# Stick-breaking attention and head norms placed by a count of TensorE's k steps; rope tables placed behind the third norm

**Profile.** One profiled execution on the slowest core, in us unless ns is written; L12 is line 12 of the kernel. 1 busy time (PEld: TensorE's weight loads), 2 busy tenths in 40 slices (PEclk: granted clock), 3 DMA queues, 4 the chain that ended last, 5 costly groups with the idle time before them and its releaser, 6 DMA issues.

```text
span 3303.3 us, 27490 instructions
## 1 busy us (share of the span) xinstructions
PE 2675.8 (81%) x9628; PEld 1566.2 (47%) x9628; DVE 1622.8 (49%) x3060; ACT 986.0 (30%) x1796; POOL 1457.4 (44%) x1256
## 2 busy tenths in 40 slices
PE   4888789778898879978999967777778777877778
PEld 2576678556565547754557642222222222222223
DVE  4655654232333243333332177786784478444442
ACT  3543322444454343443324221111111111111111
POOL 1352322222111223311004347777777777777774
PEclk8998899899998989988999989999999999999999
DMA  4322202212100112201013249999999999999997
GB/s 181 114 91 88 92 12 96 64 58 68 35 26 26 45 54 77 64 27 32 20 39 96 77 144 409 409 409 404 409 406 400 409 409 406 405 409 409 409 409 308
DMA packets 183766, 664.52 MB, mean 201 GB/s; under 512 B 20176, under 2 KB 21584, under 8 KB 183504
## 3 DMA queue, kind: packets, MB, share of 16 engines
q0 software_dynamic: 147456, 536.94, 40.9%
q1 hardware_dynamic: 36176, 125.84, 11.6%
HBM read 660.60 MB, written 2.10 MB: 201 GB/s over the span
## 4 chain that ended last, share of the span: by engine, by line
DMA 21%; PE 14%; POOL 8%; DVE 6%; issue 4%; ACT 1%; ACTq 0%; DVEq 0%; POOLq 0%
PE three_banks L899 7%; DMA late_rows<-in_down,p_misc 7%; PE two_banks L899 7%; DMA early_rows<-in_up,p_misc 6%; DMA late_rows<-in_up,p_misc 5%; POOL late_rows L2381 4%; POOL early_rows L2381 4%; DMA early_rows<-in_down,p_misc 3%; DVE late_rows L2309 2%; DVE p_scr L1721 1%; DVE early_rows L2309 1%; DVE p_misc L2275 0%; DMA raw<-in_w_tiles 0%; ACT m_ga L1285 0%; DVE p_misc L2218 0%
## 5 line engine op out<-in xcount | busy, mean ns | idle before, releaser
L2349 POOL TENSOR_TENSOR w_low<-raw,w_high 128x1024 fp32r<-128x1024 f32 (+1 forms) x156 | 384.6, 2466 | 1281.7 <-ACT w_high L1285 1281.5
L899 PE MATMUL three_banks<-late_rows,p_misc 128*128 128x512 f32 x1088 | 537.5, 621 | 164.5 <-DMA late_rows<-in_up,p_misc 127.0
L899 PE MATMUL three_banks<-early_rows,p_misc 128*128 128x512 f32 x960 | 470.6, 618 | 146.0 <-DMA early_rows<-in_up,p_misc 105.5
L899 PE MATMUL two_banks<-x_high,w_high 128*128 128x512 f32 x1168 | 512.3, 439 | 63.2 <-DVE x_low L1721 24.8
L899 PE MATMUL two_banks<-x_low,w_high 128*128 128x512 f32 x1168 | 473.6, 406 | 0.0
L899 PE MATMUL two_banks<-x_high,w_low 128*128 128x512 f32 x1168 | 473.0, 405 | 0.0
L2309 DVE CUSTOM_DVE_ANT_0 late_rows<-late_rows,two_banks 128x1024 f32<-128x1024 f32 x272 | 329.6, 1218 | 225.8 <-DMA late_rows<-in_down,p_misc 225.7
L899 PEld LDWEIGHTS three_banks<-late_rows,p_misc 128*128 128x128 f32 x1088 | 189.1, 191 | 504.6 <-DMA late_rows<-in_up,p_misc 319.2
L2309 DVE CUSTOM_DVE_ANT_0 early_rows<-early_rows,two_banks 128x1024 f32<-128x1024 f32 x240 | 290.9, 1218 | 206.7 <-DMA early_rows<-in_down,p_misc 197.2
L1285 ACT ACTIVATE p_misc<-const,p_misc 128x128 f32<-128x128 f32 x512 | 190.4, 398 | 621.3 <-PE three_banks L899 591.4
L899 PEld LDWEIGHTS three_banks<-early_rows,p_misc 128*128 128x128 f32 x960 | 166.7, 191 | 434.9 <-DMA early_rows<-in_up,p_misc 275.2
(11 more groups left out here) (331 smaller groups left out, 3177.2 us busy)
## 6 DMA issues: line engine op xcount, KB each, us to landing
raw<-in_w_tiles SPq DMA_DIRECT2D x162, 512.0 KB, 3.5
raw<-in_w_ada_T SPq DMA_DIRECT2D x48, 512.0 KB, 4.4
late_rows<-in_down,p_misc POOLq DMA_INDIRECT x272, 14.3
late_rows<-in_up,p_misc POOLq DMA_INDIRECT x272, 14.9
early_rows<-in_down,p_misc POOLq DMA_INDIRECT x240, 13.9
early_rows<-in_up,p_misc POOLq DMA_INDIRECT x240, 14.5
xT<-in_xT SPq DMA_DIRECT2D x1, 2048.0 KB, 11.1
g_q<-in_w_ada_T SPq DMA_DIRECT2D x1, 2048.0 KB, 16.3
```

Of the source, the lines that this page charges most:

```text
L899: return e.matmul(o, l, r, start=start, stop=stop)
L2349: e.tensor_tensor(low, raw_tile(slot, n), high.bitcast(F32), ALU.subtract).then_inc(*pool.done(("weights", m), ("raw_free", slot, use)))
```

**Timings so far.**

| what | value |
|---|---|
| median of 3 runs | 3302.22 us (3299.71 to 3303.17) |
| the profiled execution, its own time | 3305.14 us |
| its span in the trace | 3303.3 us |
| PE busy | 2675.8 us (81%) |
| DVE busy | 1622.8 us (49%) |
| ACT busy | 986.0 us (30%) |
| POOL busy | 1457.4 us (44%) |

**Reference program.**

```python
# second block: keys and values from hk, queries and z from hq
kv = hk @ w_kv
k_sh = _rms(kv[..., :1024].reshape(B, T, 16, 64), k_gain)      # norm of each head
v_sh = kv[..., 1024:]
q = _rms(proj[..., :1024].reshape(B, T, 16, 64), q_gain)       # norm of each head
logits = q @ k^T / 8                                           # 16 heads, causal
log_keep = where(mask, log_sigmoid(-logits), 0)
after = sum(log_keep) - cumsum(log_keep)
wts = where(mask, exp(log_sigmoid(logits) + after), 0)
o = (wts @ v_sh) * silu(z)
x = x + gate * (o @ w_out)
# third block, its start
h3 = rmsnorm(x, norm1_gain)
q = partial_rope(rmsnorm(h3 @ w_q, q_norm_gain), positions)    # cos and sin of the positions
```

**Change tried.**

`Order` gets a clock, which counts k steps of products, and the TensorE work of the attention's parts in the same unit (`WORK`). `until(time)` lets a sequence wait for a reading of that clock. The parts of a stick-breaking head and of a head norm are placed by distances on it; ticks come after every k step of this block (`pace[0] = 1`, back to 2 for its output product). Where only background sequences are left, `alone` moves the clock on by one if a tick laid nothing. The rope tables are laid after `norm_3`, and a head norm of the windowed attention begins one tick later.

```diff
+    WORK = {"stick_logits": 3, "stick_sums": 7.5, "stick_values": 3, "head_square": 1.5}
     def __init__(self):
+        self.clock = 0
     def add(self, kind, *where):
         self.items.append((kind, where))
+        self.clock += where[2] - where[1] if kind == "linear" else self.WORK.get(kind, 0)
+    def until(self, time):
+        while self.clock < time:
+            yield
+    def alone(self):
+        before = len(self.items)
+        self.tick()
+        if len(self.items) == before:
+            self.clock += 1
     def drain(self):
         while self.running:
-            self.tick()
+            self.alone()
...
     linear(D, "o1", delta_out)
     o.drain()
-    pace[0] = 2
+    pace[0] = 1
     o.add("settle", "layer2")
...
         def post(i):
+            yield from o.until(o.clock + 3)
             b = o.bank(lo, hi)
             o.add("head_square", what, i, b)
             yield
             o.add("head_norm", what, i, b)
+            yield from o.until(o.clock + 4)
             seen.add((what, i))
...
         o.add("stick_logits", h, lane, a)
-        yield
+        sent = o.clock
         o.add("stick_scale", h, lane, a)
-        yield
+        yield from o.until(sent + 2)
         o.add("stick_abs", h, lane)
-        yield
+        yield from o.until(sent + 6)
         o.add("stick_ln", h, lane)
-        yield
+        yield from o.until(sent + 8)
         o.add("stick_keep", h, lane)
-        yield
+        yield from o.until(sent + 11)
         b = own()
         o.add("stick_sums", h, lane, b)
+        sent = o.clock
         yield
         o.add("stick_after", h, lane, b)
-        yield
+        yield from o.until(sent + 2)
         o.add("stick_weights", h, lane)
-        yield
+        yield from o.until(sent + 5)
         c = o.that_bank(3 * lane)
         o.add("stick_values", h, lane, c)
+        sent = o.clock
         yield
         o.add("stick_out", h, lane, c)
         seen.add(("stick", h))
+        yield from o.until(sent + 2)
...
     while ("sb_q", KT - 1) not in seen:
-        o.tick()
+        o.alone()
...
+    pace[0] = 2
     linear(D, "o2", sb_out)
     pace[0] = 4
     o.add("settle", "layer3")
-    o.add("rope_tables")
     squares_done(2)
     o.add("norm_3", squares2)
+    o.add("rope_tables")
     def rotated(what):
         def post(i):
+            yield
             b = o.bank(4, 6)
             o.add("head_square", what, i, b)
```

**After the run.** New time over old: 0.986, so faster.

The changed kernel takes 3255.73 us (median of 4 runs, 3252.36 to 3257.56) against 3301.58 us for the kernel before (4 runs): 45.85 us less, a ratio of 0.986 with a 95% interval of 0.9843 to 0.9877. The profiled execution of the changed kernel took 3252.36 us by its own time, its span is 3250.6 us. It was the quickest of the four, so the two spans lie 52.7 us apart. 4.1 us of that were there before the first item that the change moves: the second block's first product, after identical lists, ran 4.1 us earlier. They belong to no part of the change.

A forecast was written before the change was run, and what follows sets the result against it. TensorE was taken to decide, losing time by waiting in its own fixed order. Gains of 50 + 4 + 11.5 - 2 + 1 = 64.5 us gave a forecast of 3239 us, between 3222 and 3264.

The forecast's parts named there:

- TensorE decides here, and loses by waiting: From 690 to 1100 us TensorE is busy 345 of 410 us; 65 us stand idle, 52 in the attention stretch.
- about 50 of 61 us of named waits: TensorE's 61.2 us: 28.7 for VectorE's keep, 7.4 for ScalarE's exp, 25.1 for head norms' s_z; about 50 go.
- part of the lower granted clock would come back: Attention stretch, granted clock 0.92: partial recovery estimated at 4 us of its 252.64 us busy.
- the change removes no work from TensorE: Around the change, TensorE's work was said not to be reduced; no term was given for work made dearer.
- eight k steps between logits and sums: Stick-breaking attention: the change was said to put eight k steps between a head's logits and its sums.
- a pair every 13 k steps: Stick-breaking: a pair of heads starts about every 13 k steps; eight pairs take about 104 of 120 remaining.
- the waits of 7.9 us came where only heads are left: Waits for VectorE's keep: the worst, 7.9 us each, placed where only heads remain and no product fills the gap.
- the price of the tables behind the norm: After the third norm: tables delay the first copies and weight splits of the following product, priced at 2 us.
- Their gain: Tables behind the third norm's root: TensorE's 16.06 us wait falls to near 4.5 us, 11 to 12 less.
- 54 for the block: Head norms and stick-breaking attention: 50 us of waits gone plus 4 us from the clock.
- 10.5 for the third norm and the head norms behind it: Third norm 11.5 us gained, less 2 us for delayed copies and splits, plus 1 us from later head norms.

**Why the forecast was right in direction and range, and its gain 19 us too large.**

The time fell from 3301.58 to 3255.73 us, where 3239 us, between 3222 and 3264, had been forecast. **The cause is the order that the count of k steps gives to the two lanes of stick-breaking and to the head norms: it took 43 us of waits out of TensorE's own sequence.** With this order alone, the rope tables left in their old place, the kernel took 3257.87 us, 43.2 us less than before. Moving the tables alone gave 3301.62 against 3301.03 us: nothing.

**That TensorE decides here, and loses by waiting, was right.** TensorE's busy time from the first query product to the output product is 248.9 us before and 248.6 us after, while the stretch went from 299.8 to 267.4 us. The key head norms in front of it gave 8.5 us more and the output product 1.7 us.

**That about 50 of 61 us of named waits would go was right in size, by a mechanism that was in good part another.** 47 went (61.2 to 14.2 us), 3.9 us of new ones came, 43 net, and the three stretches are 42.6 us shorter.

**That part of the lower granted clock would come back, put at 4 us, was right in direction, and what it gave was paid out again by a cost that the forecast put at nothing.** The mean clock of the stretch rose from 0.91 to 0.97 and the busy time stayed at 249 us. By kind of product (s_flat: sums and values; s_q: logits; the first two lines are the kernel before):

```profile
800.00:1099.80 299.80, 116.86 (x416) 68.64 (x416) 71.82 (x48) 80.03 (x64) 0.91 0.09 28
800.00:1099.80 299.80, 32.24 (x128) 19.90 (x128) 6.57 (x8) 9.75 (x16) 0.91 0.09 28
...
787.30:1054.70 267.40, 111.34 (x416) 65.64 (x416) 70.89 (x48) 82.31 (x64) 0.97 0.10 32
787.30:1054.70 267.40, 40.13 (x128) 23.39 (x128) 5.97 (x8) 9.67 (x16) 0.97 0.10 32
```

Sums and values became cheaper by 5.5 us, the logits dearer by 7.9. Two heads' logits in one run, as the kernel before has them, take less than the same laid apart, at full clock both times:

```profile
924.80 4.03 PE L899 MATMUL three_banks<-s_q,s_k 64*128 64x512 f32 x16
...
853.22 2.42 PE L923 MATMUL three_banks<-s_q,s_k 64*128 64x512 f32 x8
```

That is 4.03 us against twice 2.42; values take 3.93 us in one run against twice 2.37. With the logits of six pairs and the values of eight laid apart, this costs 14 times 0.8, some 11 us, an estimate from these rows; so the higher clock gave back about as much. The forecast said that the change removes no work from TensorE, and had no term for work that it makes dearer.

**That the change puts eight k steps between logits and sums and starts a pair every 13 k steps was wrong, and so was most of the reason given for the gain.** The clock counts the attention's own work too. Counted in the laid list, six of the eight pairs have five k steps (even head) or four (odd head) between logits and sums, the first pair seven and the last eight; the kernel before had ten in seven pairs and none in the last. Pairs start six to nine k steps apart, and all eight take 67, not 104. So there are fewer k steps beside the chain than before, and still the wait for VectorE's keep fell from 28.7 to 7.9 us. What fills the place is the other lane's work on TensorE, which is a matter of how the lanes stand to each other.

In the changed kernel the next even head's logits lie in front of the odd head's values, so one lane's chain on VectorE and ScalarE runs beside the other lane's products, a pair takes 26.5 us from sums to sums, and in it TensorE waits 0.78 us for VectorE's keep and 0.50 us for the head norm's square.

With only the two distances of the head norms taken out, all distances of the attention's parts kept, five of the seven pairs after the first start in step where one had (with seven or eight k steps between logits and sums, more than in the changed kernel), and the kernel took 3301.64 us: as much lost as the whole gain. There the odd lane's logits wait 2.31 us, five times, for the copy that frees their banks, which stands behind the even lane's scale on VectorE; over the logits behind such waits the granted clock reads 0.50 and 0.55 in the two places looked at, the eight products take 3.46 to 4.63 us instead of 2.42 in all five, and the whole stretch costs TensorE 270 us busy instead of 249. That it was not the place of the query squares one run shows: with the squares put back in their old place under the staggered order the kernel took 3261.84 us, 6 us more than the changed one, at an unchanged clock. A run with the squares later and the lanes in step took 3310.69 us, but its waits for the norms stayed (11.1 us after 10.0), so it tells nothing of the squares. That the order of the lanes made the difference is read from the traces and from what is left over; no run changed that order alone. And it is not the start in step by itself: in the kernel before all pairs start in step without a wait for that copy in this stretch; there it is laid in front of the other lane's scale.

**That the waits of 7.9 us came where only heads are left was a misreading, and clearing those pairs was no lever by itself.** 7.9 us is the longest wait, once, in the last pair. One of 7.6 us stands two pairs earlier, with ten k steps of products in front of it:

```profile
1014.17 6.21 PE L899 MATMUL three_banks<-s_flat,const 128*128 128x512 f32 x9 [7.64 <-DVE s_flat L1729]
...
1081.72 10.51 PE L899 MATMUL three_banks<-s_flat,const 128*128 128x512 f32 x36 [7.90 <-DVE s_flat L1729]
```

With ticks after every k step and no distances, no pair is left over, and the kernel took 3315.17 us, 14 us more than before: 27.2 us of waits for s_flat where there had been 28.7.

**The term that was most too small is the price of the tables behind the norm, put at 2 us where the trace has 7 to 9.** Their gain was sized well, 16.06 to 3.98 us of wait (12 foreseen as 11 to 12). But the engine they run on next is the one that serves the first query tile: ScalarE loads a table at 1123.08, waits 3.88 us for VectorE's angles and is free at 1131.83; two copies of weights, the first tile's copy and its square follow, and TensorE waits 7.36 us for them. The stretch behind the norm grew by 7.15 us in the changed kernel, and by 8.7 us with the tables moved alone. The forecast named delayed copies and weight splits, but priced them without a row, and did not count with ScalarE being held through a wait for VectorE. The Trainium skill prices a table load at 1283 ns (ScalarE activation tables: per-element evaluation and per-set limits, What a function is on this engine); the trace agrees with 1.28 us each, so two loads are 2.6 us of the 8.7 us for which the tables hold ScalarE, and its wait of 3.88 us for VectorE is the larger piece.

**What the clock did is told by the trace of the kernel without the two distances of the head norms.** Over one 2.31 us wait it read 0.79, and over the logits behind it 0.50, which is 1.2 GHz; 2.42 us of products became 4.63 us. The Trainium skill (TensorE: Matmul & The Clock Gate, A second HAM failure mode: psum-queue depth-cycling) tells of a bf16 kernel in which frequent small idle times of TensorE between groups of products make its clock swing between full and half rate; this row, in an fp32 kernel and behind a single wait, agrees.

The sum was 64.5 us: 54 for the block, where 42.7 came by the trace, and 10.5 for the third norm and the head norms behind it, where 4.9 came by the trace and 0 to 2 by the medians of the runs with and without this part. That the block's 50 us of waits came so close, with the k steps miscounted, is in part luck.

**What to carry to other kernels.**

Where several interleaved chains share in-order engines, the distance from one part to the next is not enough: look at how the chains stand to each other, and above all whether one chain's release of a buffer is laid behind another chain's long part. A clock in the work of the bottleneck engine sets both at once, but the phase comes out of the gates at the start of each chain, so that a change of two unrelated distances can lose as much as the whole gain. Read and count the laid order, not the parameters: a distance written as eight was four or five k steps. Compare busy time by kind of product before calling it unchanged. When work is moved out of the way of one consumer, ask which engine it will hold while it waits itself, and who comes next on that engine.

**What the runs showed of the hardware.**

Single waits of 2.31 us for VectorE's copy of a lane's output (s_o), five in the kernel without the distances of the head norms and one in the changed kernel, were each followed by eight logits products that took 3.46 to 4.63 us instead of 2.42 (granted clock 0.50 and 0.55 in two windows, 0.50 in the changed kernel); behind one, the grant stayed at 0.50 through the logits, the next products and a further wait, 11.3 us in all. On the other side, 15.0 us of waits in 8 pieces for the query norms, under the staggered order, left the mean grant at 0.97. Total waiting time does not tell what the clock will do; the runs do not show what does.

Sixteen logits products of two heads in one run took 4.03 us, eight of one head 2.42 us, both at full clock; sixteen products with the values 3.93 us, eight 2.37 us. Why products of two heads take less together was not looked into.
